# A two-layer decoder trunk on one core: the FFN as one pass of up-projections with its products in DRAM, then down-projections by token thirds in eight PSUM banks

## The edit

The FFN is cut in two phases. In the first, a loop over the 22 slabs makes both up-projection halves of a slab, convolves and multiplies, and SyncE stores the product (unsplit, 128x1032) to a DRAM tensor `gs`. In the second, for each third of the tokens, a loop over the 22 slabs loads the w_down slab and the product's third from DRAM into one of four slots, splits both, and PE accumulates all 8 output chunks in the 8 PSUM banks over the whole of F (24 matmuls per slab; the last two slabs go chunk by chunk); x is added to once per third. So w_down is loaded and split three times. The convolution tails are transposed during the last up-projections and after the first down matmuls. After layer 0, x is split by thirds and the K/V projection starts with tokens of the first third; of its first four weight pieces, two are split before the last third's slab 19 is done and two behind it, ahead of the last third's adds to x. After layer 1, results are transposed by 86-token tiles after each third and stored by thirds.

Lines of the new file only (removed lines are left out; they stand in the kernel above):

```diff
--- before.py
+++ after.py
...
+        graw = sb("graw", [P, 4, NW], F32, r2)
+        gdh = sb("gdh", [P, 4, NW], F32R, r2)
+        gdl = sb("gdl", [P, 4, NW], F32R, r2)
+        wx = sb("wx", [P, 2, 1024], F32R, r2)
...
+        wh, wl = whl[:, :, 0, :], whl[:, :, 1, :]
+        draw = (stage[:, 2, :], stage[:, 0, :], stage[:, 1, :], rb[:, 0:1024])
+        wdh = (wh[:, 2, :], wx[:, 0, :], wh[:, 0, :], wh[:, 1, :])
+        wdl = (wl[:, 2, :], wx[:, 1, :], wl[:, 0, :], wl[:, 1, :])
...
+        gs = nc.dram_tensor("gs", [DEPTH, NF, P, N], F32, kind="Internal").ap()
...
+        def down_slot(c, f):
+            return (NF * c + f) % 4
+        def down_free(S, c, f):
+            if c == 0 and f < 4:
+                return (S.up, (1, 1, 2 * NF - 1, 2 * NF)[f])
+            if f < 2:
+                return (f_dn, S.dn + (NF - 2) * c + f - 1)
+            if f < 4:
+                return (f_fin, S.fin + KC * c)
+            return (f_dn, S.dn + (NF - 2) * c + f - 3)
+        def down_loop(e, c, step, first=0):
+            for f in range(first, 4):
+                step(c, f, (NF * c + f) // 4, NF * c + f)
+            with e.Fori(1, (NF - 2) // 4) as i:
+                for k in range(4):
+                    step(c, 4 * i + k, i + (NF * c + k) // 4, 4 * i + (NF * c + k), k)
+            for f in range(NF - 2, NF):
+                step(c, f, (NF * c + f) // 4, NF * c + f)
...
+            def up(f, half):
+                sp.dma_start(stage[:, half, :].rearrange("p (k n) -> p k n", k=KC), up_src(L, half, f)).then_inc(f_up_in[half], 16)
+            def keep(f):
+                sp.wait_ge(S.prod, f + 1)
+                sp.dma_start(gs[L, bass.ds(f, 1)].rearrange("o p n -> p (o n)"), cb[:, :]).then_inc(S.kept, 16)
+            def down(c, f, q, n, k=None):
+                slot = down_slot(c, f if k is None else k)
+                if k is not None or n >= 4:
+                    sp.wait_ge(f_dl, S.dl + 2 * n - 6)
+                elif n == 3:
+                    sp.wait_ge(S.A, NF)
+                    sp.wait_ge(S.B, NF)
+                elif n:
+                    sp.wait_ge(S.lo, 2 * NF - 2 + n)
+                if c == 0:
+                    sp.wait_ge(S.kept, 16 * f + 16)
+                sp.dma_start(draw[slot], a["w_down"][L][bass.ds(f * P, P), :]).then_inc(f_wd_in[slot], 16)
+                sp.dma_start(graw[:, slot, :], gs[L, bass.ds(f, 1), :, c * NW:(c + 1) * NW].rearrange(
+                    "o p n -> p (o n)")).then_inc(f_wd_in[slot], 16)
+            begin(sp, 0)
+            up(0, 0)
+            begin(sp, 1)
+            up(0, 1)
+            with sp.Fori(1, NF) as f:
+                for half in range(2):
+                    sp.wait_ge(S.lo, 2 * f + (half - 1))
+                    up(f, half)
+                keep(f - 1)
+            for f in range(3):
+                down(0, f, 0, f)
+            keep(NF - 1)
+            down_loop(sp, 0, down, 3)
+            for c in range(1, NC):
+                down_loop(sp, c, down)
...
+            with pe.Fori(1, NF - 3) as f:
+                pe_up(pe, S, f, 0, (S.A, f))
+                pe_up(pe, S, f, 1, (S.B, f))
+            for f in range(NF - 3, NF):
+                for half in range(2):
+                    pe_up(pe, S, f, half, (S.B if half else S.A, f))
+                    pe_conv_tails(pe, S, TAILS.get((f, half), ()))
+        def pe_down(pe, L, S):
+            def one(c, f, d, slot):
+                w, wt = wdh[slot][:, d * P:(d + 1) * P], wdl[slot][:, d * P:(d + 1) * P]
+                for i, (wt_, m) in enumerate(three(w, wt, gdh[:, slot, :], gdl[:, slot, :])):
+                    mm = pe.matmul(ps[:, d, 0:NW], wt_, m, start=(f == 0 and i == 0), stop=(f == NF - 1 and i == 2))
+                return mm
+            def ready(n):
+                pe.wait_ge(f_dl, S.dl + 2 * n + 2)
+            def free(c, d):
+                if c == 0:
+                    if d < 6:
+                        pe.wait_ge(*((S.A, NF) if d < 3 else (S.B, NF)))
+                    else:
+                        pe.wait_ge(S.ct, NF // 2)
+                elif L == 0:
+                    pe.wait_ge(f_xa, S.xa + KC * (c - 1) + d + 1)
+                else:
+                    result_copied(pe, c - 1, d)
+            def step(c, f, q, n, k=None):
+                ready(n)
+                slot = down_slot(c, f if k is None else k)
+                for d in range(KC):
+                    if k is None and f == 0:
+                        free(c, d)
+                    mm = one(c, 1 if k is not None else f, d, slot)
+                mm.then_inc(f_dn, 1)
+            for c in range(NC):
+                if c == 0:
+                    for f, ds in ((0, range(6)), (1, range(6)), (0, range(6, KC)), (1, range(6, KC))):
+                        if ds[0] == 0:
+                            ready(f)
+                        elif f == 0:
+                            pe_conv_tails(pe, S, TAILS[NF, 0])
+                        for d in ds:
+                            if f == 0:
+                                free(0, d)
+                            mm = one(0, f, d, down_slot(0, f))
+                        if ds[0] == 6:
+                            mm.then_inc(f_dn, 1)
+                    for f in range(2, 4):
+                        step(0, f, 0, f)
+                else:
+                    for f in range(4):
+                        step(c, f, 0, NF * c + f)
+                with pe.Fori(1, (NF - 2) // 4) as i:
+                    for k in range(4):
+                        step(c, 4 * i + k, 0, 4 * i + (NF * c + k), k)
+                for f in range(NF - 2, NF):
+                    ready(NF * c + f)
+                for d in range(KC):
+                    for f in range(NF - 2, NF):
+                        mm = one(c, f, d, down_slot(c, f))
+                    mm.then_inc(f_fin, 1)
+                    if L == 1 and d >= 2:
+                        pe_result(pe, c, d - 2)
+                if L == 1:
+                    for d in range(KC - 2, KC):
+                        pe_result(pe, c, d)
...
+        TAILS = {(NF - 3, 0): (0, 1), (NF - 3, 1): (2, 3), (NF - 2, 0): (6, 7), (NF - 2, 1): (8, 9), (NF - 1, 0): (4,),
+                 (NF, 0): (5, 10)}
...
+            def body(f, last):
+                evac(v, S, ua, 0, f)
                 if not last:
+                    dve_slab(v, S, f + 1, 0)
+                else:
+                    for n in range(3):
+                        dve_down(v, S, 0, n, 0, n)
+                keep_tail(v, S, ua, 0, f)
+                evac(v, S, ub, 1, f)
+                if not last:
+                    dve_slab(v, S, f + 1, 1)
+                keep_tail(v, S, ub, 1, f)
+                conv_steps(v, L, S, f)
+            body(0, False)
+            with v.Fori(1, NF - 1) as f:
+                body(f, False)
+            body(NF - 1, True)
...
+        def dve_down(v, S, c, f, q, n, k=None):
+            slot = down_slot(c, f if k is None else k)
+            v.wait_ge(f_dh, S.dh + 2 * n + 1)
+            nc.vector.tensor_tensor(wdl[slot], draw[slot], wdh[slot].bitcast(F32), ALU.subtract).then_inc(f_dl, 1)
+            v.wait_ge(f_dh, S.dh + 2 * n + 2)
+            nc.vector.tensor_tensor(gdl[:, slot, :], graw[:, slot, :], gdh[:, slot, :].bitcast(F32), ALU.subtract).then_inc(f_dl, 1)
+        def act_down(act, S, c, f, q, n, k=None):
+            slot = down_slot(c, f if k is None else k)
+            act.wait_ge(f_wd_in[slot], S.wd_in[slot] + 32 * q + 32)
+            act.wait_ge(*(down_free(S, c, f) if k is None else (f_dn, S.dn + (NF - 2) * c + f - 3)))
+            nc.scalar.activation(wdh[slot], draw[slot], ACT.Copy).then_inc(f_dh, 1)
+            nc.scalar.activation(gdh[:, slot, :], graw[:, slot, :], ACT.Copy).then_inc(f_dh, 1)
...
+        def add_x(v, S, c, d):
+            v.wait_ge(f_fin, S.fin + KC * c + d + 1)
+            nc.vector.tensor_tensor(third(x[:, d, :], c), third(x[:, d, :], c), ps[:, d, 0:NW], ALU.add).then_inc(f_xa, 1)
+        def down_steps(e, S, step, c, begun):
+            for f in range(begun, 4):
+                step(e, S, c, f, (NF * c + f) // 4, NF * c + f)
+            with e.Fori(1, (NF - 2) // 4) as i:
+                for k in range(4):
+                    step(e, S, c, 4 * i + k, i + (NF * c + k) // 4, 4 * i + (NF * c + k), k)
+            for f in range(NF - 2, NF):
+                step(e, S, c, f, (NF * c + f) // 4, NF * c + f)
+            if c + 1 < NC:
+                for f in range(2):
+                    step(e, S, c + 1, f, (NF * (c + 1) + f) // 4, NF * (c + 1) + f)
+        def act_split_third(act, S, Sx, c, d):
+            act.wait_ge(f_xa, S.xa + KC * c + d + 1)
+            if d >= 3:
+                act.wait_ge(split_acc, Sx.acc + (KC - 1) * c + d - 2)
+            nc.scalar.activation(third(acc if d == 0 else sq[:, d % 2, :], c), third(x[:, d, :], c),
+                                 ACT.Square).then_inc(split_sq, 1)
```

(232 more changed lines are left out.)

280 lines of the change are left out of this document (51 added, 229 removed).

## The program it belongs to

```python
def conv_ffn(x, hist, g, w_up, cw, cb, w_down):
    h = rms_norm(x, g)
    u = jnp.einsum('btd,df->btf', h, w_up)          # 1024 -> 2 * 2816
    ext = jnp.concatenate([hist.astype(u.dtype), u], axis=1)
    T = u.shape[1]
    c = cb + sum(cw[j] * ext[:, j: j + T] for j in range(CONV_W))   # 3 taps
    a, b = jnp.split(c, 2, axis=-1)
    out = jnp.einsum('btf,fd->btd', jax.nn.silu(a) * b, w_down)     # 2816 -> 1024
    return out, ext[:, -(CONV_W - 1):]
...
for layer in range(DEPTH):
    ...
    f_out, h_new = conv_ffn(x, hist, g_ffn[layer], w_up[layer], conv_w[layer], conv_b[layer], w_down[layer])
    x = x + f_out
```

## The kernel as it stood

| | |
|---|---|
| time, median of 3 runs | 2487.79 us (2486.95 to 2488.45) |
| the profiled execution: its own time, and its span | 2494.45 us, 2492.6 us |
| PE busy | 2361.2 us (95%), 16274 matmuls |
| VectorE, ScalarE, GpSimd busy | 1358.2 us (54%), 652.4 us (26%), 258.2 us (10%) |
| mean granted TensorE clock | 0.973 |
| DMA, mean over the span; the busiest of 40 slices | 72 GB/s; 260 GB/s, at a busy share between 0.7 and 0.8 |
| one load of 512 KB of w_down, issue to landing | 3.3 us |
| eight transposes of one result chunk on PE (L1805) | 0.87 us |

### Profiler output for the unedited kernel

One profiled execution on the slowest core, in us unless ns is written; L12 is line 12 of the kernel. 1 busy time (PEld: TensorE's weight loads), 2 busy tenths in 40 slices (PEclk: granted clock), 3 DMA queues, 4 the chain that ended last, 5 costly groups with the idle time before them and its releaser, 6 DMA issues.

```text
span 2492.6 us, 40747 instructions
## 1 busy us (share of the span) xinstructions
PE 2361.2 (95%) x16274; PEld 2290.2 (92%) x16285; DVE 1358.2 (54%) x2005; ACT 652.4 (26%) x1120; POOL 258.2 (10%) x332
## 2 busy tenths in 40 slices
PE   7999999999999589999997998788999999999996
PEld 7999999999999589999996886588999999999996
DVE  5855555555555553644633775556555555555554
ACT  5422222222222431222311543223221222222222
POOL 1200000000000231523413220021000000000000
PEclk8999999999999889999998998899999999999998
DMA  5111111111110112222212776511111111111102
GB/s 176 43 43 45 40 50 50 48 44 47 46 45 22 50 64 90 78 90 82 73 66 79 240 260 189 170 61 43 51 34 50 50 50 42 50 42 50 42 26 72
DMA packets 164814, 180.50 MB, mean 72 GB/s; under 512 B 8111, under 2 KB 126655, under 8 KB 164450
## 3 DMA queue, kind: packets, MB, share of 16 engines
q1 hardware_dynamic: 164274, 178.66, 22.7%
q10 hardware_dynamic: 440, 0.45, 0.1%
HBM read 148.80 MB, written 38.01 MB: 75 GB/s over the span
## 4 chain that ended last, share of the span: by engine, by line
PE 70%; issue 14%; POOL 6%; DVE 4%; DMA 3%; ACT 1%; SPq 1%; POOLq 0%; DVEq 0%; ACTq 0%
PE ps L320 61%; POOL kn L1161 3%; PE ps L1413 2%; PE ps L1386 1%; PE ps L1397 1%; POOL sq L1163 1%; POOL kn L1169 1%; PE ps L1355 1%; PE ps L1425 1%; PE ps L628 1%; POOL sq L1164 1%; POOL sq L1166 1%; DMA kvt<-kvs 1%; DVE xl L343 1%; DVE rb L863 1%
## 5 line engine op out<-in xcount | busy, mean ns | idle before, releaser
L320 PE MATMUL ps<-xh,wh 128*128 128x344 f32 x2160 | 460.0, 321 | 13.9 <-DVE wl L737 7.1
L320 PE MATMUL ps<-xl,wh 128*128 128x344 f32 x2160 | 458.8, 321 | 0.0
L320 PE MATMUL ps<-xh,wl 128*128 128x344 f32 x2160 | 456.4, 320 | 0.0
L320 PEld LDWEIGHTS ps<-xh,wh 128*128 128x128 f32 x2160 | 363.7, 188 | 16.1 <-DVE wl L737 7.4
L320 PEld LDWEIGHTS ps<-xl,wh 128*128 128x128 f32 x2160 | 365.9, 189 | 0.0
L320 PEld LDWEIGHTS ps<-xh,wl 128*128 128x128 f32 x2160 | 360.3, 188 | 0.0
L732 ACT ACTIVATE wh<-stage 128x1024 fp32r<-128x1024 f32 x132 | 137.2, 1058 | 755.7 <-PE ps L320 755.7
L849 DVE TENSOR_TENSOR x<-x,ps 128x1032 f32<-128x1032 f32 x176 | 216.3, 1229 | 125.4 <-PE ps L320 125.4
L813 DVE TENSOR_TENSOR ub<-ps,rb 128x1032 f32<-128x1032 f32 x44 | 54.3, 1233 | 374.5 <-PE ps L320 374.5
L320 PE MATMUL ps<-gh,wh 128*128 128x344 f32 x1056 | 227.1, 324 | 24.3 <-issue 16.1
L320 PE MATMUL ps<-gl,wh 128*128 128x344 f32 x1056 | 226.8, 323 | 0.0
(11 more groups left out here) (230 smaller groups left out, 3779.7 us busy)
## 6 DMA issues: line engine op xcount, KB each, us to landing
stage<-in_w_up SPq DMA_DIRECT2D x88, 512.0 KB, 3.7
stage<-in_w_down SPq DMA_DIRECT2D x44, 512.0 KB, 3.3
stage<-in_w_kv SPq DMA_DIRECT2D x24, 512.0 KB, 4.2
kvs<-kn SPq DMA_DIRECT2D x48, 256.0 KB, 2.0
kvt<-kvs SPq DMA_DIRECT2D x16, 512.0 KB, 4.5
out_kv_w_prompt<-kvs SPq DMA_DIRECT2D x13, 512.0 KB, 5.7
om<-os_ SPq DMA_DIRECT2D x8, 792.0 KB, 5.9
stage<-in_w_q SPq DMA_DIRECT2D x12, 512.0 KB, 3.8
```

The lines of the kernel that those rows point to most:

```text
L320: mm = pe.matmul(ps[:, bank0 + c, 0:NW], w, m[:, c * NW:(c + 1) * NW], start=(i == 0), stop=(i == len(parts) - 1))
```

## Measured

Run time went up by 1.1%.

The changed kernel takes 2515.36 us (median of 4 runs, 2510.90 to 2516.69) against 2488.12 us (2486.95 to 2488.94) of the kernel before: a ratio of 1.0107, 95% interval 1.0091 to 1.0123. It is 27 us slower, where 2460 us and a gain of 28 us had been forecast. The profiled span is 2514.9 us, against 2492.6 us; these lie only 22.3 us apart, since the profiled execution of the kernel before took 2494.45 us, 6 us above its median.

What follows compares the result with a forecast made beforehand. PE was taken to bound the FFNs, with an unchanged steady state. Gains of 23 us in layer 0 and 8 us in layer 1, less 2.5 us at the FFN starts, gave 28 us: 2460 us, range 2446 to 2480.

Steps and rivals of the forecast that it cites:

- the seams of PE's work: Ends and starts of both FFNs, where PE waits: layer 0 gains 23 us, layer 1 8 us, the FFN starts lose 2.5 us.
- 9 us to everything behind the last matmul group: Layer 1's end: a tail of 9 us after the change, against 16.2 us after the last matmul group before.
- a gain of 23 us at the end of layer 0's FFN: From the last up group to the projection's slow start: 35.8 us of waits and slow start before, 13 us left after.
- 1.25 us at its start: Start of each FFN: slab 1 waits for its split behind the first eviction, costing 2.5 us for both FFNs together.
- 10.7 us saved: Layer 1 before the change: 8.0 us of wait and about 2.7 us of low clock behind it.
- 3 us for the switch: Layer 1 after the change: 3 us left where 8.0 us of wait and 2.7 us of low clock stood.
- 7 us for more transposes: Layer 1 after the change: more result transposes ahead of the end cost 7 us.
- The steady state: FFN loops: PE bounds them at full clock, 157.8 ns per matmul; number and shape of matmuls stay, so the pace stays.
- the rival: Down slabs need 185 GB/s; at 4.3 us loading each, 132 slabs lose 66 us, about 2526 us; chance of slower 0.10.

## Afterwards

### Why the prediction was wrong

The prediction added up what happens at the seams of PE's work and forecast 2460 us, a gain of 28 us. The measured time was 2515.36 us against 2488.12 us before.

**The main cause.** The change stores the result in tiles of 86 tokens, so the twelve large stores of y_prompt span 86 partitions each (four small ones span 78), and such a store keeps only about 2 of the 16 DMA engines busy: while nothing but these stores ran, the trace shows 48 GB/s and 13.6% of 16 engines (2.2 of them), where the stores over 128 partitions of the kernel before ran at 254 GB/s and a share of 0.89. The computation was over at 2460.05 us of the span, and the program then waited 54.9 us for the stores. With each 86-partition store cut into one of 80 and one of 6 partitions, and nothing else touched, the changed kernel took 2459.74 us, 1.1% less than the kernel before (ratio 0.9891, 0.9866 to 0.9915), and its span ended 6.4 us behind the last matmul group, where it had been 56.9 us. Given stores of 86 and 42 partitions, the kernel before went from 2489.87 to 2536.59 us. So the row count of the stores costs the changed kernel about 54 us by the two ratios to the kernel before (1.0107 and 0.9891), of which the tails of the two traces show 50.5 us, and it turns a gain of 27 us into a loss of 27 us.

**The step that failed.** The forecast gave 9 us to everything behind the last matmul group. Measured were 56.9 us; with the stores cut at 80 partitions, 6.4 us (2448.84 to 2455.2 us). The forecast gives no working for its 9 us, and it has no term for what a store's row count does to its speed, though the change names tiles of 86 tokens, where the kernel before stored 128.

The Trainium skill has the rule, in "DMA: Bandwidth & Descriptors", section "Why a DMA increments its semaphore by 16 and not by 1": a DMA runs on the largest number of engines up to 16 that divides the slowest dimension of both sides. By that rule 86 rows give 2 engines, 80 rows 16, 84 and 42 rows 14. The runs agree: 2.2 engines' worth of time for 86 rows, 279 GB/s at a share of 0.93 with 80 and 6, 264 GB/s at 0.86 with 84 and 2, and, where the kernel before stored 86 and 42 rows by turns, 44 GB/s with bursts of up to 162 GB/s, which I read as the two sizes.

**The late start makes it worse, but is not the cause.** SyncE issued the stores of all three thirds only when all slab loads had been issued, from 2429.30 us on. With the stores of thirds 0 and 1 issued early, at 86 partitions still, the kernel took 2512.08 us: the slab loads queued behind them, PE waited twice 15.1 us for slabs, and the last third's stores ran at 49 GB/s. With those of thirds 0 and 1 left out, it took 2477.03 us, and the last third's stores alone needed 26 us. At full width the late start costs next to nothing: with 80 and 6 partitions the backlog drained at 279 GB/s under the last down-projections.

**Layer 0: the seam was forecast right, to about 2 us.** Forecast was a gain of 23 us at the end of layer 0's FFN, less 1.25 us at its start. A mark close behind both is the K/V projection's second group of weights, where GpSimd resumes after a pause of 51 us, in the chain of the kernel before and of the changed one:

```profile
943.17 51.56 issue
994.78 1.28 POOL kn L1161
...
919.77 51.35 issue
971.16 1.29 POOL kn L1283
```

It comes 23.6 us earlier. Counted from the first up-projection it lies at 888.1 us in both traces of the kernel before, the plain one and the one with stores of 86 and 42 partitions, and at 860.8 to 865.5 us in the five of the changed kernel. The start of the attention's output projection came 24.0 us earlier, but that mark moves by 9 us between runs of one kernel up to there (1615.03 and 1624.00 us), so it says little. Idle time of PE had been 9.6 and 15.0 us in the two stretches behind the last up-projection; it was 5.0 us at the switch and 5.0 us at the projection's start.

**Layer 1: no gain ahead of the end.** Apart from the tail, the forecast had layer 1 about 0.6 us slower: 10.7 us saved, 3 us for the switch, 7 us for more transposes and 1.25 us at the start. Measured: 5.6 us slower, 834.0 us against 828.4 (832.6 to 833.8 us in the three traces of the changed kernel that differ only in the stores at the end). The switch was the term that was too small: 5.3 us idle, and a mean clock of 0.93 over 23 us, which is about 1.6 us more (an estimate, 7% of 23 us); that is some 7 us where 3 us had been forecast. Another 1.0 us went where PE's transposes of results at the ends of thirds 0 and 1 waited for x. Of the 5.3 us, PE waited 3.6 us for slab 3 and 1.7 us for the convolution tails. The chain shows what I had not followed through, the order of SyncE:

```profile
2196.68 1.25 DVE cb L929
2197.92 0.02 issue
2197.94 0.35 SPq L728
...
2198.40 0.37 SPq L741
2198.76 0.04 issue
2198.81 6.12 DMA graw<-gs
2204.92 0.02 issue
2204.94 1.06 ACT whl L981
```

The load of slab 3 stands behind the store of the last product, and that store waits for the product (`cb`, until 2197.92 us); only then do slab 3's loads (L741) go out, and they take 6.12 us to land. PE comes to slab 3 before that. No run took this order away, so that it caused the 3.6 us is read from the chain alone.

**The near hit of the repaired kernel is part luck.** With the stores cut at 80 partitions the kernel took 2459.74 us, where 2460 us had been forecast. Three misses cancel in that: layer 0's seam gave 2 us more than forecast, layer 1 up to its last matmul group 5 us less, and the tail 3 us more (6.4 us and not 9).

**The steady state, and the rival.** That the loops would keep their pace was right: PE was busy for 481.17 of 482 us in layer 0's up loop and for 62.00 of 62.00 us in the down loop, at full clock. The way to a slower kernel that the forecast named, slab loads that do not keep up with 185 GB/s, did not come about: layer 0's down loop ran at 199 to 201 GB/s with no idle time between the changes of third. The kernel did end slower, but through the one transfer that the list of ways left out.

### What to carry to other kernels

When a change alters the tile height of anything that goes through DMA, ask what divides the new row count before reckoning with bytes: 86 rows (2 x 43) moved at 48 GB/s, and the same bytes as 80 + 6 or 84 + 2 rows at 279 and 264 GB/s. Where a tile height is forced by another constraint, as here by 1032 / 12, cut each store at a height with a divisor near 16; it costs one more DMA issue. Close a forecast by walking the last transfers of the program one by one, since nothing is left behind which a rate five times lower could hide; and moving such stores forward is no cure, since they then hold up the loads behind them.

### What the runs showed of the hardware

- A store of 86 partitions keeps the work of 2.2 of 16 DMA engines going (13.6% of their time), at 48 GB/s; stores cut at 84 partitions are not slow (264 GB/s at a share of 0.86), so a multiple of 16 is not needed.
- Slow stores hold up what is issued behind them on the same queue: with 86-partition stores ahead of them, slab loads came up to 15.1 us late for PE, though the 16 DMA engines had a busy share of only 0.14 while those stores drained (2280 to 2296 us, 49 GB/s).
- The issue itself takes as long as the data when such stores stand in line: nine of them kept SyncE's queue for 56.46 us, and the last seven took 51.09 us, 7.3 us each on the mean, which is what 344 KB take at 48 GB/s.
